# RG-LRU gates behind three projections, an eviction without the parameters, and layer norms as two fused VectorE operations a tile

## The chip, the core and the metric

The kernel runs on one core of one Trainium2 chip. A core has TensorE (PE; its weight loads are listed as PEld), VectorE (DVE), ScalarE (ACT), GpSimd (POOL) and the queue engine SyncE (SP), and 16 DMA engines. The engines run their own instruction streams in order and wait for one another on semaphores. The metric is device time in microseconds (us) of one launch, as a median over runs; lower is better. TensorE's clock is granted at one of two levels, 1.2 and 2.4 GHz; the profile shows it as a share of the higher one (1.0 or 0.5).

## The reference, cut to what matters

One inference step of a decoder of two layers over 512 prompt tokens and 8 sample tokens (520 rows of 1024 values), in fp32. Each layer:

```
proj = x @ w_in                         # 3584 columns: xa ga qb fb vb gb qc kc vc gc
u  = conv4(xa) + conv_b                 # RG-LRU: causal convolution with 4 taps
r  = sigmoid(u @ w_r + b_r); i = sigmoid(u @ w_i + b_i)
a  = exp(8 r logsigmoid(lambda)); b = sqrt(1 - a^2) * i * u
ya = scan(h = a h + b) * gelu(ga)
yb = HGRN2(qb, fb, vb, gb); yc = retention(qc, kc, vc, gc)
x  = layernorm(alpha x + [ya yb yc] @ w_out, ln1_g, ln1_b)
x  = layernorm(alpha x + moe(x),             ln2_g, ln2_b)   # 16 experts, top 2 of one group
layernorm(x, g, b) = (x - mean) * rsqrt(var + 1e-5) * g + b  # over 1024 values
```

## The kernel before

All engines' programs are written by hand, with every semaphore. Weights come in units of 512 KB. SP loads a unit into one of the slots of `raw`; in the mixer GpSimd splits a unit into a high and a low part (`mixer_parts`, a TENSOR_SCALAR on L473 and a TENSOR_TENSOR on L475), for which it waits until PE has used the unit four before it (`m_used`). The first four units of a layer are split by ACT and DVE instead. PE multiplies each split unit in three products (`project`; one projection of 256 columns is two units, L582 for column-major and L590 for token-major results). The results lie in PSUM in two quads of four banks, which all engines take in turn: `turn()` on each engine counts the same sequence, and `quad_free` says when the quad is free again.

The order of a layer's mixer on PE: the transposes of x (L566), the projections xa, ga, fb, qb, then the two gate products of the RG-LRU (L609), which wait for `u_ready` (DVE's convolution, L1448 and L1450), then vb, gb, the transposes of the final states (L618), and the seven level products of HGRN2 (L638), retention, and the output projection (L784). ACT takes the results out of PSUM in the same order (`part()`): xa on L974 to L976, behind a wait for `params_ready`; ga as a gelu (L981); fb as two sigmoids (L983, L984); qb as a silu (L989); then the gates' sigmoids (L998), tanh (L1003) and exp (L1005), after which it signals `tanh_a`. Then it copies vb (L1010), and takes the square root (L1016) that DVE's chain needs, which goes back to DVE as `sqrt_a`.

DVE works out the small parameters of a layer from loaded vectors (L1403 to L1437; a ladder of eight pairs of 128x2 operations on L1426 and L1428 is most of it) and signals `params_ready`. Then follow the convolution, and behind `tanh_a` the RG-LRU's chain: L1457 to L1465, the HGRN2 gate's values L1470 to L1473, then behind `sqrt_a` L1475, the scans L1478, the states and y (L1479 to L1487), which releases PE's L618. L1494 to L1501 prepare HGRN2, and L1509 takes PE's first level product.

The first layer norm: DVE aggregates the statistics of the five row tiles (tile 4 has 8 rows), ACT takes the square root for all five (L1184), DVE inverts it and forms -mean/std, ACT normalizes each tile (L1188, one ACTIVATE with scale and bias), and gain and bias are applied by DVE in two TENSOR_TENSORs a tile (`gain`, L1737 and L1739), for tile 3 by GpSimd (L504, L506). PE then transposes the tiles (L804) and forms the router's logits (L795) behind tile 3's transposes.

The second layer norm runs tile by tile in the order 4, 0, 1, 2, 3: ACT scales the first gathered expert row (`scale_first`, L1223), DVE adds both rows (`add_rows`, L1868 and L1870), takes statistics (L1955, L1957), ACT takes the root and normalizes (`scale_tile`, L1230 and L1232), and DVE applies `gain` of a tile behind the statistics of the next:

```
for i, t in enumerate(TAIL_ORDER + (None,)):
    if t is not None:
        scale_first(t, done)                 # ACT
    if i > 0:
        scale_tile(TAIL_ORDER[i - 1], i - 1)
```

so that ACT waits for the rows of the second tile before it takes the first tile's root.

Of the kernel before, what the change touches and what calls it, by code (L numbers as in the profile page):

```python
# [7 lines left out]
P = 128  # L8
# [38 lines left out]
NORM_ORDER = (0, 3, 1, 2, 4)  # L47
GPSIMD_TILE = 3
VECTOR_TILES = [t for t in range(TILES) if t != GPSIMD_TILE]

# [71 lines left out]
def rows_of(t):  # L122
    return P if t < TILES - 1 else DEC_BATCH


def build_program(nc, A, O):
# [6 lines left out]
    with ctx:  # L133
# [33 lines left out]
        lnrs = sb("lnrs", [P, TILES, 2])  # L167
# [75 lines left out]
        def z(off, *dims):  # L243
# [50 lines left out]
          y_high y_low mv_ready std_ready lnrs_ready ln_scaled ln_loaded ln1_done ln1_done_g x1T_ps x1T_sb lgT_ps lgT_sb  # L294
          lg_ps mask_ready pos_ps routed first_high first_low
          blanked rows_out xt_ps xe_high xe_low silu_done h_done ht_ps ht_high ht_low
          ye_sb out_rows got_scaled combined ln2_scaled out_done""".split()
# [24 lines left out]

        def tile_done(name, layers, t):

            if t == GPSIMD_TILE:
                return s[name + "_g"], layers + 1
            return s[name], layers * (TILES - 1) + (t if t < GPSIMD_TILE else t - 1) + 1

# [137 lines left out]
        def _(pool):  # L466
# [20 lines left out]
            for l in range(DEPTH):  # L487
# [13 lines left out]
                xt = x[:, GPSIMD_TILE, :]  # L501
                pool.wait_ge(s["ln_loaded"], l * 64 + 32)
                pool.wait_ge(s["ln_scaled"], l * TILES + NORM_ORDER.index(GPSIMD_TILE) + 1)
# [34 lines left out]
        def _(pe):  # L538
            pe.wait_ge(s["ident_loaded"], 32)
            for l in range(DEPTH):  # L540
# [57 lines left out]
                for part in ("xa", "ga", "fb", "qb"):  # L598
                    project(False)


                pe.wait_ge(s["u_ready"], l + 1)
                for gate in range(2):
# [7 lines left out]
                    op.then_inc(s["gates_ps"], 1)  # L611
                project(True)
# [186 lines left out]
                for t in range(TILES):  # L799
                    r = rows_of(t)  # L800
                    pe.wait_ge(*tile_done("ln1_done", l, t))
# [118 lines left out]
        def _(act):  # L920
# [14 lines left out]
            for l in range(DEPTH):  # L935
# [37 lines left out]
                act.wait_ge(s["params_ready"], l + 1)  # L973
# [14 lines left out]
                b, q4 = part()  # L988
                nc.scalar.activation(quad4(b_q), q4, ACT.Silu)  # L989
                act.drain()  # L990
                act.sem_inc(s["q_silu"], 1)
                act.sem_inc(quad_free[b // 4], 1)

# [13 lines left out]
                act.sem_inc(s["tanh_a"], 1)  # L1007

# [176 lines left out]
                act.wait_ge(s["lnrs_ready"], l * (TILES + 1) + 1)  # L1185
                for t in NORM_ORDER:
                    r = rows_of(t)
                    nc.scalar.activation(x[0:r, t, :], x[0:r, t, :], ACT.Identity, bias=lnrs[0:r, t, 1:2],  # L1188
                                         scale=lnrs[0:r, t, 0:1]).then_inc(s["ln_scaled"], 1)
                for t in range(TILES):  # L1190
                    r = rows_of(t)
                    b = turn()
                    act.wait_ge(*tile_done("ln1_done", l, t))
# [32 lines left out]
                def scale_tile(t, i):  # L1226
# [4 lines left out]
                    act.wait_ge(s["lnrs_ready"], l * (TILES + 1) + i + 2)  # L1231
                    nc.scalar.activation(x[0:r, t, :], x[0:r, t, :], ACT.Identity, bias=lnrs[0:r, t, 1:2],  # L1232
                                         scale=lnrs[0:r, t, 0:1]).then_inc(s["ln2_scaled"], 1)
# [90 lines left out]
                for i, t in enumerate(TAIL_ORDER + (None,)):  # L1324
                    if t is not None:
                        scale_first(t, done)
                    if i > 0:
                        scale_tile(TAIL_ORDER[i - 1], i - 1)
# [15 lines left out]
        def _(dve):  # L1344
# [32 lines left out]
            for l in range(DEPTH):  # L1377
# [75 lines left out]
                turns[0] += 4  # L1453
                turns[0] += 2
# [266 lines left out]
                def norm_stats():  # L1721
                    dve.drain()
                    for t in range(TILES):
                        r = rows_of(t)
                        V.bn_aggr(mv[0:r, t, :], stats[0:r, t, 0:24])
                    dve.drain()
                    dve.sem_inc(s["mv_ready"], 1)
                    dve.wait_ge(s["std_ready"], l * (TILES + 1) + 1)
                    V.reciprocal(lnrs[:, :, 0], lnrs[:, :, 0])
                    dve.drain()  # L1730
                    STT(lnrs[:, :, 1], mv[:, :, 0], -1.0, lnrs[:, :, 0], ALU.mult, ALU.mult)
                    dve.drain()
                    dve.sem_inc(s["lnrs_ready"], 1)

                def gain(t, gb):
                    r = rows_of(t)
                    TT(x[0:r, t, :], x[0:r, t, :], gb[0:r, 0, :], ALU.mult)  # L1737
                    dve.drain()
                    TT(x[0:r, t, :], x[0:r, t, :], gb[0:r, 1, :], ALU.add)  # L1739
                    dve.drain()  # L1740

                norm_stats()
                dve.wait_ge(s["ln_loaded"], l * 64 + 32)
                for t in VECTOR_TILES:
                    dve.wait_ge(s["ln_scaled"], l * TILES + NORM_ORDER.index(t) + 1)
                    gain(t, lngb1)
                    dve.sem_inc(s["ln1_done"], 1)
# [249 lines left out]
```

## Time and profile before

| | |
|---|---|
| median of 3 runs | 1702.54 us (1695.67 to 1703.29) |
| the profiled execution | 1705.9 us, span of the trace 1704.0 us |
| mean granted TensorE clock | 0.852 |
| PE busy | 1328.0 us, 78% of the span |
| DVE busy | 1044.7 us, 61% |
| ACT busy | 746.5 us, 44% |
| POOL busy | 323.9 us, 19% |
| moved by DMA | 321.50 MB |

A busy share is a mean over stages with different limits: the expert stages of the two layers (from about 506 to 810 us and 1346 to 1650 us) are one thing, the mixers, norms and routing between them another. What one edit is worth has to be read in its own stage. Times are from the start of the span; layer 0 ends at about 865 us.

### The profile page before, as it was taken

Reading aid. Unit: us, or ns where it says so; the run is one execution under the profiler, and the core shown is the slowest. Engines: PE = TensorE matmul, PEld = TensorE weight load, DVE = VectorE, ACT = ScalarE, POOL = GpSimd, SP = SyncE. Lnnn points to the kernel's source line nnn. Section 1 sums busy time; section 2 is a strip of 40 time slices with the busy share of each in tenths; the row PEclk is TensorE's granted clock in tenths of the full one; section 3 lists DMA queues with packets and bytes.
Section 4 is the critical chain, followed back from the end, with each engine's and each line's share of the span. In section 5 each row is a group of like instructions: output and inputs, shape, how many; then the busy total and the mean of one; then the engine's idle time right before and its main releaser. Section 6 shows DMA issues by size and latency. Waiting matters only on the chain.

```text
span 1704.0 us, 23141 instructions
## 1 busy us (share of the span) xinstructions
PE 1328.0 (78%) x8114; PEld 1158.6 (68%) x8114; DVE 1044.7 (61%) x1268; ACT 746.5 (44%) x804; POOL 323.9 (19%) x190
## 2 busy tenths in 40 slices
PE   7668989979419999999059589898783399999960
PEld 7667879769318777777059588787772387777750
DVE  3487260642538888887653953525425388888857
ACT  2231211210328888887423312121102488888853
POOL 1530152602120000000215313344111200000010
PEclk9885888969759999999569768798896699999995
DMA  7740131323068999998502201222220699999943
GB/s 192 239 136 2 52 112 53 99 61 116 1 223 323 386 375 396 389 393 290 188 19 82 63 25 32 83 87 65 78 99 18 246 374 392 394 397 392 393 162 120
DMA packets 169948, 321.50 MB, mean 189 GB/s; under 512 B 42968, under 2 KB 106128, under 8 KB 169744
## 3 DMA queue, kind: packets, MB, share of 16 engines
q1 hardware_dynamic: 126128, 248.37, 40.2%
q10 hardware_dynamic: 38624, 53.30, 9.0%
q0 software_dynamic: 5120, 18.81, 2.8%
q8 instruction: 48, 0.79, 0.2%
q14 instruction: 28, 0.23, 0.0%
HBM read 278.16 MB, written 42.31 MB: 188 GB/s over the span
## 4 chain that ended last, share of the span: by engine, by line
PE 46%; DVE 22%; issue 12%; ACT 8%; DVEq 4%; DMA 3%; ACTq 2%; SPq 2%; POOL 1%; POOLq 0%
PE ps L582 12%; PE ps L889 8%; PE ps L784 6%; DVE ws L1881 4%; PE ps L866 4%; PE ps L590 3%; ACT ws L1242 2%; DVE ws_more L1881 2%; PE ps L638 2%; PE ps L730 2%; SPq L383 1%; DVE x L1739 1%; DVE x L1737 1%; DMA xd<-x,di 1%; PE ps L848 1%
## 5 line engine op out<-in xcount | busy, mean ns | idle before, releaser
L582 PE MATMUL ps<-xsT,ws 128*128 128x260 f32 x2112 | 273.1, 294 | 23.8 <-ACTq L977 13.9
L582 PEld LDWEIGHTS ps<-xsT,ws 128*128 128x128 f32 x2112 | 270.4, 200 | 26.2 <-ACTq L977 14.1
L866 PE MATMUL ps<-ws,XeT 128*128 128x512 f32 x1152 | 276.3, 396 | 1.5 <-DVE XeT L1887 1.5
L866 PEld LDWEIGHTS ps<-ws,XeT 128*128 128x128 f32 x1152 | 215.4, 189 | 48.0 <-issue 2.3
L475 POOL TENSOR_TENSOR ws<-raw,ws 128x1024 fp32r<-128x1024 f32 x64 | 163.6, 2556 | 11.8 <-issue 2.9
L1881 DVE TENSOR_TENSOR ws<-raw,ws 128x1024 fp32r<-128x1024 f32 x128 | 152.0, 1220 | 19.0 <-ACT ws L1242 18.7
L473 POOL TENSOR_SCALAR ws<-raw 128x1024 fp32r<-128x1024 f32 x64 | 81.6, 1275 | 371.9 <-issue 346.4
L1242 ACT ACTIVATE ws<-raw 128x1024 fp32r<-128x1024 f32 x128 | 129.0, 1055 | 19.2 <-PE ps L889 15.6
L784 PE MATMUL ps<-ws,xsT 128*128 128x256 f32 (+1 forms) x960 | 121.0, 290 | 10.6 <-DVE xsT L1702 10.6
L784 PEld LDWEIGHTS ps<-ws,xsT 128*128 128x128 f32 (+1 forms) x960 | 114.6, 178 | 16.8 <-issue 11.1
L523 POOL DMA_INDIRECT yb<-yd,do x4 | 3.5, 872 | 641.7 <-DMA yd<-yb 641.1
L1881 DVE TENSOR_TENSOR ws<-raw_a,ws 128x1024 fp32r<-128x1024 f32 x96 | 111.9, 1216 | 3.3 <-ACT ws L1242 3.0
L1242 ACT ACTIVATE ws<-raw_a 128x1024 fp32r<-128x1024 f32 x96 | 98.7, 1058 | 13.2 <-PE ps L866 13.2
L889 PE MATMUL ps<-ws,hT 128*128 128x512 f32 x384 | 95.8, 399 | 0.0
L889 PE MATMUL ps<-ws_more,hT 128*128 128x512 f32 x384 | 94.8, 396 | 0.0
L866 PE MATMUL ps<-ws_more,XeT 128*128 128x512 f32 x384 | 94.6, 395 | 0.0
L590 PE MATMUL ps<-ws,xsT 128*128 128x256 f32 (+1 forms) x720 | 87.1, 282 | 4.4 <-DVEq L1623 3.6
L1887 DVE TENSOR_TENSOR XeT<-ps,XeT 128x1024 fp32r<-128x1024 f32 x32 | 39.1, 1220 | 81.7 <-ACT XeT L1255 81.7
L590 PEld LDWEIGHTS ps<-ws,xsT 128*128 128x128 f32 (+1 forms) x720 | 81.6, 169 | 10.1 <-DVEq L1623 4.4
L848 PE MATMUL ps<-tab,Xe 128*128 128x128 f32 x256 | 36.8, 293 | 64.7 <-DMA Xe<-xd 64.7
L889 PEld LDWEIGHTS ps<-ws_more,hT 128*128 128x128 f32 x384 | 72.2, 188 | 17.1
L866 PEld LDWEIGHTS ps<-ws_more,XeT 128*128 128x128 f32 x384 | 72.2, 188 | 16.9
(349 smaller groups left out, 2044.9 us busy)
## 6 DMA issues: line engine op xcount, KB each, us to landing
raw<-in_exp_w_up SPq DMA_DIRECT2D x96, 512.0 KB, 8.5
raw<-in_exp_w_gate SPq DMA_DIRECT2D x64, 512.0 KB, 8.4
raw<-in_w_in SPq DMA_DIRECT2D x56, 512.0 KB, 4.1
raw_b<-in_exp_w_gate SPq DMA_DIRECT2D x48, 512.0 KB, 8.7
raw_a<-in_exp_w_down SPq DMA_DIRECT2D x48, 512.0 KB, 5.1
raw_b<-in_exp_w_down SPq DMA_DIRECT2D x48, 512.0 KB, 7.6
raw_a<-in_exp_w_up SPq DMA_DIRECT2D x32, 512.0 KB, 8.5
raw<-in_exp_w_down SPq DMA_DIRECT2D x32, 512.0 KB, 8.6
```

What stands on the lines that cost most here:

```text
L473: nc.gpsimd.tensor_scalar(dst[0], raw[:, slot, :], 1.0, 0.0, ALU.mult, ALU.add)
L475: nc.gpsimd.tensor_tensor(dst[1], raw[:, slot, :], dst[0].bitcast(f32), ALU.subtract).then_inc(s["m_low"], 1)
L582: op = nc.tensor.matmul(ps[:, b + 2 * c + th, 0:HALF], w[a][:, k, c * P:(c + 1) * P], xsT[:, bb, 4 * half + k, th * HALF:(th + 1) * HALF], ...
L590: op = nc.tensor.matmul(ps[0:r, b + t % 4, 256 * (t // 4):256 * (t // 4) + 256], xsT[:, bb, 4 * half + k, t * P:t * P + r], w[a][:, k, :], ...
L638: op = nc.tensor.matmul(ps[:, b + 2 * (h % 2) + t // 2, at:at + w], kk[pr, c, sl], q, start=True, stop=True, skip_group_check=True)
L784: op = nc.tensor.matmul(ps[0:r, b + t % 4, 256 * (t // 4):256 * (t // 4) + 256], ysT[:, bb, 4 * half + k, t * P:t * P + r], w[a][:, k, :], ...
L848: op = nc.tensor.transpose(ps[:, 2 * e + k // 4, (k % 4) * P:(k % 4) * P + SLOTS], rows[:, k, :], ident)
L866: op = nc.tensor.matmul(ps[:, 2 * e + m, :], XeT[:, bb, e, 2 * q + kk, :], w[a][:, kk, :], start=q + kk + i3 == 0, stop=q == 3 and kk == 1 ...
L889: op = nc.tensor.matmul(ps[:, 4 + 2 * e + half, :], hT[:, e, bb, q, :], expert_split(k0, a)[:, half * 512:half * 512 + 512], start=q + i3 ...
L1242: nc.scalar.activation(expert_split(k, 0), expert_raw(k), ACT.Copy).then_inc(s["w_high"], 1)
L1881: TT(expert_split(k, 1), expert_raw(k), expert_split(k, 0).bitcast(f32), ALU.subtract)\
L1887: TT(XeT[:, 1, e].rearrange("p k c -> p (k c)"), ps[:, 2 * e:2 * e + 2, :].rearrange("p b c -> p (b c)"), XeT[:, 0, e].rearrange("p k c -> ...
```

## The change

The RG-LRU gates move one projection ahead on PE and on ACT: behind xa, ga and fb, and in front of qb. The wait for `params_ready` moves on ACT from the eviction of xa to the gates. In both norms ACT no longer normalizes and GpSimd no longer takes part. DVE does a tile in two SCALAR_TENSOR_TENSORs: `centre`, (x - mean) * gain, and `finish`, times 1/std plus bias. ACT still takes the root, in the second norm now directly behind `scale_first` of the same tile (`deviation`). The order of tiles in the first norm becomes 0 to 4.

```diff
@@ PE
-                for part in ("xa", "ga", "fb", "qb"):
+                for part in ("xa", "ga", "fb"):
                     project(False)
                 pe.wait_ge(s["u_ready"], l + 1)
...
                     op.then_inc(s["gates_ps"], 1)
+                project(False)
                 project(True)
@@ ACT
                 b, q4 = part()
-                act.wait_ge(s["params_ready"], l + 1)
                 nc.scalar.activation(a_x[:, :, 3:3 + HALF], pv[:, :, 0, :], ACT.Copy)
...
-                b, q4 = part()
-                nc.scalar.activation(quad4(b_q), q4, ACT.Silu)
...
+                act.wait_ge(s["params_ready"], l + 1)
                 for gate, dst in enumerate((a_r, a_i)):
...
                 act.sem_inc(s["tanh_a"], 1)
+                b, q4 = part()
+                nc.scalar.activation(quad4(b_q), q4, ACT.Silu)
...
-                act.wait_ge(s["lnrs_ready"], l * (TILES + 1) + 1)
-                for t in NORM_ORDER:
-                    nc.scalar.activation(x[0:r, t, :], x[0:r, t, :], ACT.Identity, bias=lnrs[0:r, t, 1:2],
-                                         scale=lnrs[0:r, t, 0:1]).then_inc(s["ln_scaled"], 1)
...
-                for i, t in enumerate(TAIL_ORDER + (None,)):
...
+                for i, t in enumerate(TAIL_ORDER):
+                    scale_first(t, done)
+                    deviation(t, i)
@@ POOL
-                nc.gpsimd.tensor_tensor(xt, xt, lngb1[:, 0, :], ALU.mult)
-                pool.drain()
-                nc.gpsimd.tensor_tensor(xt, xt, lngb1[:, 1, :], ALU.add).then_inc(s["ln1_done_g"], 1)
@@ DVE
+                def centre(t, gb):
+                    r = rows_of(t)
+                    STT(x[0:r, t, :], x[0:r, t, :], mv[0:r, t, 0:1], gb[0:r, 0, :], ALU.subtract, ALU.mult)
+                def finish(t, gb, done):
+                    r = rows_of(t)
+                    STT(x[0:r, t, :], x[0:r, t, :], lnrs[0:r, t, 0:1], gb[0:r, 1, :], ALU.mult, ALU.add).then_inc(s[done], 1)
...
+                centre(0, lngb1)
+                dve.wait_ge(s["std_ready"], l * (TILES + 1) + 1)
+                V.reciprocal(lnrs[:, :, 0], lnrs[:, :, 0])
+                dve.drain()
+                for i, t in enumerate(NORM_ORDER):
+                    if i:
+                        centre(t, lngb1)
+                        dve.drain()
+                    finish(t, lngb1, "ln1_done")
...
+                for i, t in enumerate(TAIL_ORDER):
+                    r = rows_of(t)
+                    add_rows(t, i, done)
...
+                    dve.sem_inc(s["mv_ready"], 1)
+                    centre(t, lngb2)
+                    dve.drain()
+                    dve.wait_ge(s["std_ready"], l * (TILES + 1) + i + 2)
+                    V.reciprocal(lnrs[0:r, t, 0:1], lnrs[0:r, t, 0:1])
+                    dve.drain()
+                    finish(t, lngb2, "x_tile_ready")
```

## Rows read from the trace of the kernel before

**Rows 1.** Windows: span, busy us (count) by engine, clock, DMA share, GB/s

```profile
core 0: us, PE busy (x) PEld busy (x) DVE busy (x) ACT busy (x) POOL busy (x), PEclk, DMA share, GB/s
...
58.00:62.00 4.00, 4.00 (x28) 4.00 (x28) 3.85 (x10) 1.96 (x2) 0.00 (x0) 0.77 0.79 281
...
506.00:810.00 304.00, 292.07 (x1344) 239.22 (x1344) 253.03 (x234) 251.32 (x264) 0.00 (x0) 0.99 0.95 359
```

**Rows 2.** Chain that ended last, front of layer 0: start, us, engine and work

```profile
55.02 0.60 ACT mixer L974
```

**Rows 3.** Timeline, front of layer 0: start, us, work, [idle before and releaser]

```profile
40.29 2.40 POOL L475 TENSOR_TENSOR ws<-raw,ws 128x1024 fp32r<-128x1024 f32 x1 [0.51 <-DMA raw<-in_w_in]
40.37 2.34 DVE L1426 TENSOR_TENSOR lamt<-lamt 128x2 f32<-128x2 f32 x1
...
53.28 0.16 DVE L1426 TENSOR_TENSOR lamt<-lamt 128x2 f32<-128x2 f32 x1
...
56.26 24.78 PE L582 MATMUL ps<-xsT,ws 128*128 128x260 f32 x192 [13.91 <-ACTq L977]
56.32 1.40 DVE L1448 TENSOR_SCALAR mixer<-mixer,convw,convb 128x512 f32<-128x512 f32 x4 [1.42 <-ACTq L978]
...
57.79 5.21 DVE L1450 SCALAR_TENSOR_TENSOR mixer<-mixer,convw 128x512 f32<-128x512 f32 x12
...
64.03 1.05 POOL L473 TENSOR_SCALAR ws<-raw 128x1024 fp32r<-128x1024 f32 x1 [10.85 <-issue]
```

**Rows 4.** Timeline of layer 0, from the gates to the first level product

```profile
80.87 3.67 PE L609 MATMUL ps<-mixer,gw 128*128 128x260 f32 x16
...
84.92 14.41 PE L590 MATMUL ps<-ws,xsT 128*128 128x256 f32 x120 [0.38 <-ACTq L1000]
...
102.10 1.07 ACT L1016 ACTIVATE mixer<-mixer 128x1040 f32<-128x1040 f32 x1
...
106.94 3.42 DVE L1475 TENSOR_TENSOR mixer<-mixer 128x1040 f32<-128x1040 f32 x1
...
117.77 0.58 PE L618 MATMUL ps<-tab,outst 128*20 128x128 f32 x2 [6.99 <-DVEq L1488]
...
121.85 2.29 DVE L1509 TENSOR_TENSOR mixer<-ps,tab 128x2048 f32<-128x2048 f32 x1
```

**Rows 5.** Timeline, the same stage of layer 1

```profile
875.38 47.73 PE L582 MATMUL ps<-xsT,ws 128*128 128x260 f32 x384 [2.40 <-DVEq L1392]
...
893.74 11.09 DVE L1450 SCALAR_TENSOR_TENSOR mixer<-mixer,convw 128x512 f32<-128x512 f32 x12
...
964.20 2.29 DVE L1509 TENSOR_TENSOR mixer<-ps,tab 128x2048 f32<-128x2048 f32 x1 [0.39 <-PE ps L638]
```

**Rows 6.** Timeline, first norm of layer 0

```profile
434.99 0.30 ACT L1184 ACTIVATE lnrs<-mv,eps 128x5 f32<-128x5 f32 x1 [59.24 <-DVEq L1726]
...
438.48 3.29 DVE L1739 TENSOR_TENSOR x<-x,mixer 128x1024 f32<-128x1024 f32 x1
...
449.19 3.46 PE L804 MATMUL ps<-tab,x 128*128 128x128 f32 x16 [0.71 <-DVEq L1740]
...
452.59 3.68 PE L795 MATMUL ps<-mixer,rw 128*16 128x260 f32 x16
```

**Rows 7.** Timeline, second norm of layer 0

```profile
827.31 1.15 ACT L1223 ACTIVATE raw_a<-raw_a,weight 128x1024 f32<-128x1024 f32 x1 [7.00 <-DMA raw_a<-yd,do]
...
830.68 1.28 DVE L1868 SCALAR_TENSOR_TENSOR x<-x,keep_x,raw_a 128x1024 f32<-128x1024 f32 x1 [0.20 <-issue]
...
853.56 1.28 DVE L1868 SCALAR_TENSOR_TENSOR x<-x,keep_x,Xe 128x1024 f32<-128x1024 f32 x1 [0.19 <-issue]
...
860.86 0.16 DVE L1969 SCALAR_TENSOR_TENSOR lnrs<-mv,lnrs 128x1 f32<-128x1 f32 x1
...
863.65 1.23 DVE L1739 TENSOR_TENSOR x<-x,lngb 128x1024 f32<-128x1024 f32 x1
```

**Rows 8.** Timeline, second norm of layer 1

```profile
1665.62 1.28 DVE L1868 SCALAR_TENSOR_TENSOR x<-x,keep_x,raw_a 128x1024 f32<-128x1024 f32 x1 [0.21 <-issue]
...
1699.10 1.23 DVE L1739 TENSOR_TENSOR x<-x,lngb 128x1024 f32<-128x1024 f32 x1
```

More of the change, by code:

```diff
@@ L45 @@
 CAPACITY = PASSES * SLOTS
-NORM_ORDER = (0, 3, 1, 2, 4)
-GPSIMD_TILE = 3
-VECTOR_TILES = [t for t in range(TILES) if t != GPSIMD_TILE]
+NORM_ORDER = (0, 1, 2, 3, 4)
 GATE_DONE, UP_DONE, DOWN_DONE = [4, 12], [8, 16], [20, 24]
@@ L293, in build_program @@
           cds_ps cs_ready co_ps co_sb cmean_ps cd_ready csq_sb cvar_ps cvar_sqrt y_c cs_out cs_in
[L294 removed]
+          y_high y_low mv_ready std_ready  ln_loaded ln1_done x1T_ps x1T_sb lgT_ps lgT_sb
           lg_ps mask_ready pos_ps routed first_high first_low
           blanked rows_out xt_ps xe_high xe_low silu_done h_done ht_ps ht_high ht_low
[L297 removed]
+          ye_sb out_rows got_scaled combined out_done""".split()
         s = {}
@@ L1007, in _ @@
                 act.sem_inc(s["tanh_a"], 1)
+                b, q4 = part()
+                nc.scalar.activation(quad4(b_q), q4, ACT.Silu)
+                act.drain()
+                act.sem_inc(s["q_silu"], 1)
+                act.sem_inc(quad_free[b // 4], 1)
                 b, q4 = part()
@@ L1719, in _ @@
                     column_stats(cc, 4)
[L1721 to L1733, printed above, removed]
@@ new lines, in finish @@
+                def finish(t, gb, done):
+                    r = rows_of(t)
+                    STT(x[0:r, t, :], x[0:r, t, :], lnrs[0:r, t, 0:1], gb[0:r, 1, :], ALU.mult, ALU.add).then_inc(s[done], 1)
+                dve.drain()
+                for t in range(TILES):
+                    r = rows_of(t)
+                    V.bn_aggr(mv[0:r, t, :], stats[0:r, t, 0:24])
+                dve.drain()
+                dve.sem_inc(s["mv_ready"], 1)
+                dve.wait_ge(s["ln_loaded"], l * 64 + 32)
@@ L1949, in _ @@
                 dve.wait_ge(s["ln_loaded"], l * 64 + 64)
[L1950 to L1971 removed]
+                for i, t in enumerate(TAIL_ORDER):
+                    r = rows_of(t)
+                    add_rows(t, i, done)
+                    for h in range(2):
+                        V.bn_stats(stats[0:r, t, 6 * h:6 * h + 6], x[0:r, t, h * 512:(h + 1) * 512])
+                    dve.drain()
+                    V.bn_aggr(mv[0:r, t, :], stats[0:r, t, 0:12])
+                    dve.drain()
+                    dve.sem_inc(s["mv_ready"], 1)
+                    centre(t, lngb2)
+                    dve.drain()
+                    dve.wait_ge(s["std_ready"], l * (TILES + 1) + i + 2)
+                    V.reciprocal(lnrs[0:r, t, 0:1], lnrs[0:r, t, 0:1])
+                    dve.drain()
+                    finish(t, lngb2, "x_tile_ready")
 _IN = ["x_prompt", "x_sample", "state_rglru_h", "state_conv", "state_hgrn", "state_ret", "w_in", "conv_w", "conv_b",
```

61 lines of the change are left out of this document (5 added, 56 removed).

## The prediction

> **What bounds the kernel now.** I read the windows by stage first. In the expert stage PE is busy for 292 of 304 us with DMA at 0.95 [rows 1]; the change does not touch it, but it starts when the work before it ends. So what counts is the length of the chain outside that stage, and I followed the chain of waits through the three places that are edited.
>
> In the front of layer 0 the chain runs from the parameters' last load through DVE's ladder of tiny operations to ACT's eviction of xa at 55.02 [rows 2]. Only then does PE go on: it stood still for 13.91 us before fb and qb [rows 3]. The ladder is slow because GpSimd splits weights at the same time: a 128x2 operation that elsewhere takes 0.16 us took 2.34, for as long as GpSimd's TENSOR_TENSOR of 2.40 ran [rows 3]. Later in both layers the chain goes from the gates over ACT to DVE and back to PE's L618, which waited 6.99 us for DVE [rows 4]. In both norms DVE sets the pace, with one pass over ACT in each tile's path [rows 6 to 8].
>
> **Gates, layer 0.** Without its wait xa is evicted before ga is done, and PE can go on with fb when GpSimd has split the fifth unit, at 40.29 + 2.40 = 42.7 [rows 3]. A projection takes 47.73 / 4 = 11.9 us at full clock [rows 5], so fb ends at 54.6. Then PE meets the gates, and these wait for `u_ready`: the stall moves, it does not go. What is late next is DVE. At 53.28, when GpSimd had finished the first four units that it splits in this layer, DVE had 55.0 - 53.3 = 1.7 us of parameters left, and the convolution is 1.40 + 5.21, with gaps 6.7 [rows 2, 3]. Undisturbed, `u_ready` would come at 53.3 + 1.7 + 6.7 = 61.7. But GpSimd's next unit, which started only at 64.03 before since it needs a unit that PE had not used [rows 3], is now free by about 49, and the one after it by 54.6: both fall on DVE's parameters and convolution. In layer 1 the same twelve operations took 11.09 us instead of 5.21 beside the splits of two units [rows 3, 5], so 2.9 us a unit; two cost 5.9, and `u_ready` is at 67.5. The Trainium skill (SBUF — State Buffer, section SBUF: two separate sides) says that a DVE operation with two SBUF inputs and a GpSimd operation that reads SBUF exclude each other for a whole instruction, and the loser blocks fully. By that rule the two units cost their own length, an estimated 6.9 us, and `u_ready` would be at 68.6; the stretched 0.16 us operation agrees with it.
>
> After 13 us of idling PE starts at the low clock: from its restart at 56.26 the window up to 62 has a mean of 0.77, so low until about 59.9, 3.6 us [rows 1, 3]. The gates' 16 products take 3.67 us at the full clock, 0.23 each [rows 4]; eight of them at twice that and eight at 0.23 are about 5.6 us. Gates to 73.1, qb 11.9 to 85.0: vb starts where it started before, at 84.92 [rows 4]. PE itself gains nothing in layer 0.
>
> DVE does. ACT's root comes 0.1 + 1.3 + 1.4 + 1.07 after vb's end, V = 84.92 + 14.41 = 99.3, that is at 103.2 (102.10 + 1.07) [rows 4], since ACT copies vb first. Before, DVE then still had L1470 to L1473 to do and began L1475 at 106.94; now `tanh_a` comes about 13 us earlier, all that is done while DVE waits for the root, and L1475 starts at V + 4.0 = 103.3. From there to L618 it was 117.77 - 106.94 = 10.8 us, of which L1475 itself lost 3.42 - 1.23 = 2.2 to GpSimd; now 8.6, so L618 at 111.9, gain 5.9 [rows 4] (1.23 is what a TENSOR_TENSOR of that size takes alone [rows 7]). From L618 to L1509 it was 4.1 us. GpSimd's split after gb's end now falls there instead of earlier, and costs up to 2.40 + 1.05 = 3.45 [rows 3]: gain between 2.4 and 5.9. I take 4.5. If GpSimd did not get in the way of the convolution, V would come 5.8 earlier, and the gain would be near 11; if the gates started later than 68, it would fall one for one.
>
> **Gates, layer 1.** PE runs the four projections without a break [rows 5], and the convolution ends at 893.74 + 11.09 = 904.8, before fb's end at 875.38 + 35.8 = 911.2: no new stall. PE's work up to V is the same, only in another order, so V stays, and the rest is as in layer 0 (L1509 stood at 964.20): 2.4 to 5.9, I take 4.5. Removing the wait for the parameters gives nothing here.
>
> **First norm.** The statistics are there at 434.99 [rows 6]. A fused operation on 128x1024 with a per-partition scalar takes 1.28 us as L1868 does [rows 7]; subtract with multiply is not in the trace, and I take the same. `centre` of tile 0 ends at 436.3 with the root hidden behind it, the reciprocal takes 0.25 with its drain, `finish` ends at 437.9; each further tile costs 2.56, so tile 3 is ready at 445.6. Before, tile 0 alone was held to 438.48 + 3.29 = 441.8 by GpSimd's share [rows 6]. PE transposes two tiles in 3.46 us, one in under 2.0, and starts the logits at 447.6 instead of 452.59 [rows 6]: gain 5.0, and in layer 1 the same. Bounds: 4.0, if the transposes run at the low clock and their evictions queue up, to 6.5, if PE, which waits less, keeps the high clock.
>
> **Second norm.** A tile's period on DVE was (853.56 - 830.68) / 3 = 7.63 us [rows 7]. Two TENSOR_TENSORs of 1.23 become two fused operations of 1.28; the small L1969 with its drains goes, which I put at 0.35: 7.3. Start: ACT's first root no longer stands behind the second tile's rows, which landed at 827.31. Tile 4 is finished by then, and tile 0 starts when its first row is scaled, at 827.31 + 1.15 + 0.1 = 828.55 instead of 830.68: 2.1 [rows 7]. End: the last tile took 863.65 + 1.23 - 853.56 = 11.3, because ACT's pass and the gain followed at the end; now 7.3. So 2.1 + 3 x 0.33 + 4.0 = 7.1 in layer 0. In layer 1 tile 0 could not start before 1665.6 [rows 8], since tile 4's two operations now come first; the end was 1700.33, and is 1665.6 + 4 x 7.3 = 1694.8: 5.5. Bounds: 5 to 8 and 4.5 to 6.5.
>
> GpSimd's removed work was in front of nothing but its wait for the routing. ACT's table loads and the earlier silu of qb are hidden behind PE's projections; uncovered, one load would cost 1.3.
>
> **Sum.** 4.5 + 4.5 + 2 x 5.0 + 7.1 + 5.5 = 31.6. The profiled execution took 1705.9, 1.9 more than its span and 3.4 more than the median shown, so 1674.3 on its scale and **1670.9** on the median's.
>
> **Rivals.**
> - The gates' move gives nothing: the vacated wait comes back in full before the gates, or the split behind gb takes all of DVE's lead. For it: vb's start does not move by my own sum. Against: L1470 to L1473 leave the chain in both layers. The norms alone are 22.6: 1680. Chance 0.12.
> - GpSimd does not disturb the convolution: `u_ready` at 61.7, layer 0 gains 5.9 + 5.8, layer 1 5.9; 17.6 + 22.6 = 40: 1662. For it: the following unit's data might land late. Against: layer 1's 11.09. Chance 0.10.
> - The gain ahead of the expert stages is lost in them: DMA is at 0.95 there, and if weights could not start earlier, 9 + 10 would go, and 12.6 stay: 1690. Against: PE's 292 of 304, and loads that are released by the splits. Chance 0.04.
> - Slower: the fused form is dear. Eight such operations stand on each norm's path, 32 in all; 31.6 / 32 = 0.99, so from 2.27 us each the change loses. At 3.29, the longest 128x1024 operation of rows 6, they would cost 64 more: 1735. Against: L1868 at 1.28 has the same operands, and the 3.29 had GpSimd beside it, which is gone. Chance 0.03.
>
> **How the numbers follow.** My forecast (a gain of 24 to 40, 1662 to 1679) has 0.70, and the last 0.01 is for no change at all. The lows of all parts are 2.4 x 2 + 8 + 9.5 = 22.3, the highs 11.7 + 5.9 + 13 + 14.5 = 45.1: 1657 to 1680. The runs of before spread over 7.6 us, so I give the range 1657 to 1684; it leaves out the third and the fourth rival and the edges. Half a per cent (8.5 us) is about what a measurement of this kernel can tell from no change: faster 0.95, same 0.02, slower 0.03.
>
> **What would show it.** PE's pause of 13.9 us before fb gone, and one of some 13 between fb and the gates; the convolution in layer 0 stretched by two splits; L1475 starting within 0.2 us of ACT's root; L618 waiting about 1 us instead of 7; fused operations of 1.28 us, 2.56 a tile in the first norm; logits 12.6 us after the statistics instead of 17.6; a period of 7.3 in the second. I am wrong if `u_ready` in layer 0 comes after 70, if a fused operation is over 1.5 us, or if the splits meet DVE elsewhere than I placed them.

## The result and the profile after

The changed kernel took **1682.55 us** (median of 4 runs, 1675.9 to 1682.82) and the kernel before 1702.84 on the same chip: a ratio of 0.988 [0.985, 0.991]. Predicted were 1670.9 us and a range of 1657 to 1684. So the direction was right and the time lies in the range, but the gain is 20.3 us and not 31.6.

The profiled execution took 1682.52 us with a span of 1680.7, against 1705.9 and 1704.0 before. First the front of layer 0, DVE and GpSimd together (timeline; it answers to [rows 3]):

```profile
52.99 1.05 POOL L465 TENSOR_SCALAR ws<-raw 128x1024 fp32r<-128x1024 f32 x1
...
54.19 2.34 POOL L467 TENSOR_TENSOR ws<-raw,ws 128x1024 fp32r<-128x1024 f32 x1
54.37 2.18 DVE L1402 TENSOR_TENSOR lamt<-lamt 128x2 f32<-128x2 f32 x1
...
56.50 1.05 POOL L465 TENSOR_SCALAR ws<-raw 128x1024 fp32r<-128x1024 f32 x1
...
57.70 2.34 POOL L467 TENSOR_TENSOR ws<-raw,ws 128x1024 fp32r<-128x1024 f32 x1
57.72 2.34 DVE L1407 TENSOR_SCALAR lamt<-lam 128x2 f32<-128x2 f32 x1
...
60.60 1.40 DVE L1424 TENSOR_SCALAR mixer<-mixer,convw,convb 128x512 f32<-128x512 f32 x4
62.09 5.22 DVE L1426 SCALAR_TENSOR_TENSOR mixer<-mixer,convw 128x512 f32<-128x512 f32 x12
```

Two more splits now run at 53 to 60, and both hold DVE's tiny operations, 2.2 to 2.3 us for what takes 0.16 alone. The convolution itself runs undisturbed behind them. PE's side of the same stretch:

```profile
42.47 11.77 PE L568 MATMUL ps<-xsT,ws 128*128 128x260 f32 x96 [1.13 <-POOL ws L467]
67.39 5.48 PE L594 MATMUL ps<-mixer,gw 128*128 128x260 f32 x16 [13.15 <-DVEq L1427]
```

PE's pause of 13.91 us before fb is down to 1.13, and a pause of 13.15 stands before the gates instead. The stage from vb to the first level product (it answers to [rows 4]), and its end in layer 1 (to [rows 5]):

```profile
84.23 14.35 PE L576 MATMUL ps<-ws,xsT 128*128 128x256 f32 x120
...
98.61 1.03 ACT L996 ACTIVATE mixer<-ps 128x1024 f32<-128x1024 f32 x1 [13.14 <-PE ps L576]
...
101.35 1.08 ACT L1002 ACTIVATE mixer<-mixer 128x1040 f32<-128x1040 f32 x1
...
102.45 1.24 DVE L1450 TENSOR_TENSOR mixer<-mixer 128x1040 f32<-128x1040 f32 x1 [9.00 <-ACT mixer L1002]
...
111.17 0.38 PE L604 MATMUL ps<-tab,outst 128*20 128x128 f32 x2 [1.07 <-DVEq L1463]
...
112.06 2.59 POOL L467 TENSOR_TENSOR ws<-raw,ws 128x1024 fp32r<-128x1024 f32 x1 [0.16 <-issue]
112.38 2.83 DVE L1470 TENSOR_SCALAR mixer<-mixer 128x1040 f32<-128x1040 f32 x1
...
117.93 2.29 DVE L1484 TENSOR_TENSOR mixer<-ps,tab 128x2048 f32<-128x2048 f32 x1
...
944.90 2.29 DVE L1484 TENSOR_TENSOR mixer<-ps,tab 128x2048 f32<-128x2048 f32 x1
```

DVE waits 9.00 us for ACT's root, which stands behind the copy of vb; L604 waits 1.07 instead of 6.99; GpSimd's split falls on L1470. The first norm of both layers on PE and, for tile 0 and tile 3, on DVE (it answers to [rows 6]; L1699 is `centre`, L1704 `finish`):

```profile
429.30 1.28 DVE L1699 SCALAR_TENSOR_TENSOR x<-x,mv,mixer 128x1024 f32<-128x1024 f32 x1
...
430.78 1.28 DVE L1704 SCALAR_TENSOR_TENSOR x<-x,lnrs,mixer 128x1024 f32<-128x1024 f32 x1
...
438.45 1.28 DVE L1704 SCALAR_TENSOR_TENSOR x<-x,lnrs,mixer 128x1024 f32<-128x1024 f32 x1
439.88 1.94 PE L790 MATMUL ps<-tab,x 128*128 128x128 f32 x8 [1.49 <-DVE x L1704]
441.75 4.25 PE L781 MATMUL ps<-mixer,rw 128*16 128x260 f32 x16
...
447.08 3.67 PE L781 MATMUL ps<-mixer,rw 128*16 128x260 f32 x16 [0.49 <-ACTq L1178]
...
1271.69 5.69 PE L781 MATMUL ps<-mixer,rw 128*16 128x260 f32 x16
```

The logits of the first half start 441.75 - 429.30 = 12.5 us after the first `centre`, but they take 4.25 and 5.69 us where the second ones take 3.67. The second norm, first operation of each 128-row tile in layer 0, and the last operation in both layers (it answers to [rows 7, 8]):

```profile
821.07 1.28 DVE L1842 SCALAR_TENSOR_TENSOR x<-x,keep_x,raw_a 128x1024 f32<-128x1024 f32 x1 [0.76 <-ACT raw_a L1204]
...
828.27 1.28 DVE L1842 SCALAR_TENSOR_TENSOR x<-x,keep_x,raw_a 128x1024 f32<-128x1024 f32 x1
...
842.66 1.28 DVE L1842 SCALAR_TENSOR_TENSOR x<-x,keep_x,Xe 128x1024 f32<-128x1024 f32 x1
...
848.66 1.28 DVE L1704 SCALAR_TENSOR_TENSOR x<-x,lnrs,lngb 128x1024 f32<-128x1024 f32 x1
...
1674.77 1.29 DVE L1704 SCALAR_TENSOR_TENSOR x<-x,lnrs,lngb 128x1024 f32<-128x1024 f32 x1
```

The period of a tile is (842.66 - 821.07) / 3 = 7.20 us, and nothing follows behind the last tile.

To see where the time went I cut each profiled span at the same rows, five columns for layer 0 and five for layer 1. The cuts are at the start of the rows named, and for norm 1 at the end of one: **front**, to the first level product's sum (L1484, before L1509); **middle**, to the last sum of the output projection; **norm 1**, to the end of the second logits; **experts**, routing included, to the last eviction of the experts' outputs; **norm 2**, to the next projection's first product, or in layer 1 to the end. The rows below the first two are the experiments of the next section, with their median time.

| us | front | middle | norm 1 | experts | norm 2 | front | middle | norm 1 | experts | norm 2 | span | median |
|---|---|---|---|---|---|---|---|---|---|---|---|---|
| before | 121.8 | 308.9 | 30.3 | 347.7 | 66.7 | 88.8 | 306.2 | 30.3 | 348.1 | 55.2 | 1704.0 | 1702.8 |
| after | 117.9 | 307.0 | 25.8 | 350.5 | 58.0 | 85.7 | 309.7 | 27.6 | 348.1 | 50.5 | 1680.7 | 1682.6 |
| gates_only | 117.3 | 305.5 | 31.4 | 349.7 | 66.6 | 85.1 | 305.8 | 30.4 | 348.1 | 55.2 | 1695.1 | 1689.4 |
| norm1_only | 121.2 | 309.2 | 25.9 | 349.5 | 66.1 | 88.8 | 305.9 | 26.2 | 349.4 | 55.2 | 1697.2 | 1699.2 |
| norm2_only | 121.4 | 305.9 | 30.3 | 348.9 | 57.1 | 89.5 | 300.1 | 30.3 | 348.7 | 50.3 | 1682.7 | 1684.3 |
| after_again | 117.3 | 301.2 | 25.8 | 350.3 | 58.0 | 85.7 | 309.5 | 26.0 | 350.2 | 50.5 | 1674.4 | 1678.2 |
| hold_unit8 | 110.8 | 304.0 | 25.8 | 350.6 | 57.8 | 85.7 | 309.6 | 27.6 | 348.0 | 50.5 | 1670.4 | 1672.9 |
| root_first | 112.2 | 301.3 | 25.8 | 350.5 | 57.8 | 81.3 | 303.8 | 26.0 | 350.2 | 50.5 | 1659.4 | 1665.2 |
| hold_root | 107.1 | 308.4 | 25.9 | 350.6 | 58.1 | 81.1 | 303.7 | 27.7 | 348.6 | 50.5 | 1661.7 | 1658.2 |
| norm1_warm | 116.8 | 303.7 | 24.3 | 351.3 | 57.1 | 86.3 | 306.8 | 24.6 | 350.9 | 50.5 | 1672.5 | 1674.3 |
| norm1_again | 121.7 | 306.5 | 25.9 | 349.3 | 66.0 | 88.9 | 309.6 | 26.1 | 349.6 | 55.2 | 1698.7 | 1700.1 |
| no_norm1 | 116.9 | 300.2 | 30.3 | 348.7 | 56.3 | 86.6 | 300.5 | 30.4 | 347.4 | 50.2 | 1667.4 | 1672.8 |
| before_again | 120.9 | 305.9 | 30.3 | 347.7 | 66.9 | 88.8 | 306.1 | 30.3 | 347.0 | 55.5 | 1699.3 | 1702.2 |
| hold_root_warm | 107.7 | 305.9 | 24.3 | 351.3 | 56.9 | 82.0 | 308.4 | 24.6 | 351.0 | 50.5 | 1662.5 | 1658.3 |

Two things are to be seen. The edited stages repeat within 2 us from kernel to kernel. The middle, which no edit touches, varies between 300 and 310, in both layers and in both kernels.

### The profile page after: what moved, and what is told of

Its sections match the earlier page's. It is cut to its first block, busy times and chain, and to the rows that moved or that the text cites. A ratio compares the mean times of both kernels' runs of the same rounds, so it can differ in the third digit from the quotient of the medians.

```text
span 1680.7 us, 23071 instructions
## 1 busy us (share of the span) xinstructions
PE 1333.7 (79%) x8114; PEld 1155.9 (69%) x8114; DVE 1044.7 (62%) x1260; ACT 720.7 (43%) x782; POOL 314.6 (19%) x186
## 4 chain that ended last, share of the span: by engine, by line
PE 60%; DVE 16%; issue 7%; DVEq 5%; ACT 5%; DMA 3%; SPq 2%; POOL 1%; ACTq 1%; POOLq 0%
PE ps L852 14%; PE ps L568 12%; PE ps L875 8%; PE ps L770 6%; PE ps L576 5%; DVE ws L1855 3%; PE ps L834 2%; SPq L375 2%; PE ps L716 1%; PE ps L624 1%; DMA xd<-x,di 1%; POOL xd L499 1%; PE ps L781 1%; ACT ws L1220 1%; DVEq L1843 1%
## 5 line engine op out<-in xcount | busy, mean ns | idle before, releaser
L852 PE MATMUL ps<-ws,XeT 128*128 128x512 f32 x1152 | 281.1, 399 | 1.6 <-DVE XeT L1861 1.6
L568 PEld LDWEIGHTS ps<-xsT,ws 128*128 128x128 f32 x2112 | 266.7, 196 | 13.6 <-issue 5.6
L1855 DVE TENSOR_TENSOR ws<-raw_a,ws 128x1024 fp32r<-128x1024 f32 x96 | 111.9, 1217 | 3.6 <-ACT ws L1220 3.6
```

What stands on the lines that cost most here:

```text
L568: op = nc.tensor.matmul(ps[:, b + 2 * c + th, 0:HALF], w[a][:, k, c * P:(c + 1) * P], xsT[:, bb, 4 * half + k, th * HALF:(th + 1) * HALF], ...
L852: op = nc.tensor.matmul(ps[:, 2 * e + m, :], XeT[:, bb, e, 2 * q + kk, :], w[a][:, kk, :], start=q + kk + i3 == 0, stop=q == 3 and kk == 1 ...
L1855: TT(expert_split(k, 1), expert_raw(k), expert_split(k, 0).bitcast(f32), ALU.subtract)\
```

## The experiments

Two theories stood at the start. A: every part pays in its own stage, and the shortfall comes from stages that were not edited, by TensorE's clock. B: what the gates gain ahead is given back later in the mixer.

**One part at a time.** Each of the three parts was made alone on the kernel before, and the full change was run again as after_again. The short diffs:

```
gates_only  PE:  project fb, then gates, then qb     ACT: xa evicted without params_ready, silu of qb behind tanh
norm1_only  DVE: centre, finish per tile; ACT scaling pass and GpSimd's tile removed
norm2_only  DVE: add_rows, centre, finish per tile; ACT: scale_first, deviation only
```

> Only the gates' move and the eviction without the parameters; both norms as before. Theory A (every part pays in its own stage, what is missing was lost in stages that nobody edited): the way to the first HGRN2 level product is 3.9 us shorter in layer 0 and 3.1 in layer 1, as in the changed kernel, the time 7 us lower, some 1696. Theory B (the lead of the gates is given back in the rest of the mixer, which took 3.5 us longer in layer 1 of the changed kernel): 3 us lower or less, 1700, with the rest of the mixer longer by as much as the front is shorter.

> Only the first norm in two fused operations. Theory A: from the last output projection to the second logits 4.5 us shorter in layer 0 and 2.8 in layer 1 as in the changed kernel, up to 5 in each where TensorE has the high clock again by the time of the logits; 7 to 10 us lower, some 1694. Theory B does not differ here. If fused operations cost more beside something else, they would be over 1.28 us.

> Only the second norm in two fused operations, with the root directly behind the first scaled row. Theory A: a period of 7.2 us a tile instead of 7.6, from the end of the experts to the next layer's first projection 8 to 9 us shorter, at the end 4.7 shorter; 13 us lower, some 1690. Theory B: the same or more, since it has to carry most of the change's 20 us together with the first norm.

> The changed kernel unaltered, for its spread. Theory A: the edited stages repeat within 0.5 us of the first profile (3.9, 4.5, 8.7, 3.1, 2.8, 4.7), and the stages that were not edited (the rest of the mixer, which was 2.0 shorter in layer 0 and 3.5 longer in layer 1, and the experts, 2.6 longer in layer 0) come out differently from one profile to the next. Theory B: the rest of the mixer in layer 1 is again some 3.5 us longer than before.

The kernel before took 1700.14 us on this chip. The ratios: gates_only 0.995 [0.993, 0.998], norm1_only 1.000 [0.998, 1.001], norm2_only 0.991 [0.989, 0.992], after_again 0.988 [0.986, 0.990]. In the table each part shortens its own stages by what it shortens them in the full change. gates_only's middle is not longer than before's (305.5 and 305.8 against 308.9 and 306.2), so B falls, although its sign for after_again came (the middle of layer 1 was 309.5 again): what makes that stage long is not the gates. The times that A gave did not come: 1689.4 for 1696, 1699.2 for 1694, 1684.3 for 1690. And after_again's stages repeat within 0.5 us but for the front of layer 0 (0.6) and the first norm of layer 1 (26.0 us for 27.6). The surprise is norm1_only: 4.4 and 4.2 us shorter in its stages, nothing in the time.

**Holding GpSimd back.** The prediction put 5.9 us on two splits that fall on DVE's front. Here GpSimd starts the first of them only when the convolution has ended:

```diff
+                    if k == 8:
+                        wait_apart(pool, s["u_ready"], l + 1)
```

> The changed kernel, with one wait more: GpSimd holds back the split of its fifth unit (the ninth of the mixer) until u_ready, in each layer. My theory is that two splits, at 52.99 and 56.50 in layer 0, are what holds DVE's parameters and convolution, as the prediction priced them (5.9 us). Then in layer 0 no operation of the ladder takes 2 us any longer after 53, the gates start at 61.5 to 62.5 instead of 67.4, vb starts 5 to 6 us earlier than 84.2, and the front of layer 0 (117.9 us to the first level product's sum) is 4.5 to 6 us shorter; layer 1 does not change, since its convolution ends ahead of the fifth unit's split. About 5 us less in all than the changed kernel's 1678 to 1682. Rival: the parameters' own loads and dependencies hold DVE, the stretched operations are only a symptom; then the gates stay within 1 us of 67.4 and the held splits make vb late, so that the time rises by up to 6 us.

DVE in the front of layer 0 of this kernel:

```profile
51.58 0.17 DVE L1406 TENSOR_SCALAR lamt<-lamt 128x2 f32<-128x2 f32 x1
51.82 0.16 DVE L1404 TENSOR_TENSOR lamt<-lamt 128x2 f32<-128x2 f32 x1
...
54.58 5.22 DVE L1428 SCALAR_TENSOR_TENSOR mixer<-mixer,convw 128x512 f32<-128x512 f32 x12
```

From 51.3 us on, where the fourth split ends, no tiny operation is stretched any longer; the gates start at 59.88 instead of 67.39, vb at 77.11 instead of 84.23, and the front is 7.1 us shorter. Of this 1.8 us are an earlier start of GpSimd's splits in this execution (its fourth ended at 51.24, in the changed kernel at 53.02). From that end to `u_ready` it is 54.58 + 5.22 - 51.24 = 8.6 us here and 62.09 + 5.22 - 53.02 = 14.3 in the changed kernel: two splits cost 5.7 us. The gates came earlier than I had expected by this start. The time: 1672.94, a ratio of 0.983 [0.980, 0.986] to the kernel before, which took 1699.37 on this chip (the next three kernels ran on it too).

**The root ahead of the copy of vb.** The prediction left DVE waiting for a root that ACT takes behind its copy of vb:

```diff
+                act.wait_ge(s["ratio_ready"], l + 1)
+                nc.scalar.activation(a_t[:], a_t[:], ACT.Sqrt).then_inc(s["sqrt_a"], 1)
                 b, q4 = part()
                 nc.scalar.activation(b_v[:, 0:4, :]
...
-                act.wait_ge(s["ratio_ready"], l + 1)
-                nc.scalar.activation(a_t[:], a_t[:], ACT.Sqrt).then_inc(s["sqrt_a"], 1)
```

> The changed kernel, with ACT's root taken ahead of its copy of vb instead of behind it; nothing else moves. My theory is that vb's end, by way of this copy, sets the start of the recurrence on DVE (L1450 waited 9.00 us for the root in both layers). Then L1450 starts 7.5 to 9 us earlier against vb's end, PE's first small product L604 no longer waits for DVE (1.07 and 1.10 us), L1470 and L1476 are done before gb's end, and each layer's front is 3 to 5 us shorter: 6 to 10 us in all from the changed kernel's 1678 to 1682. Rival: the level products need PE's gb and ACT's work behind it in any case, and DVE's earlier work only waits there; then L604 moves by its 1.1 us at most, and the time by about 2 us in all.

Layer 0 of this kernel (the root's line is L996 here):

```profile
88.89 1.08 ACT L996 ACTIVATE mixer<-mixer 128x1040 f32<-128x1040 f32 x1 [2.85 <-DVEq L1441]
...
92.14 3.42 DVE L1450 TENSOR_TENSOR mixer<-mixer 128x1040 f32<-128x1040 f32 x1
...
108.71 0.38 PE L604 MATMUL ps<-tab,outst 128*20 128x128 f32 x2
...
112.20 2.29 DVE L1484 TENSOR_TENSOR mixer<-ps,tab 128x2048 f32<-128x2048 f32 x1 [2.46 <-PE ps L624]
```

L1450 starts 9.1 us after vb's start (83.00) instead of 18.2 and no longer waits, though it now runs beside a split and takes 3.42 us instead of 1.24; L604 does not wait for DVE, and at the end DVE waits for PE instead. The fronts are 5.7 and 4.4 us shorter, where the theory had 3 to 5 each. The time, 1665.23 or 0.980 [0.978, 0.983], is better than these 10 us; the two middles of its profile were 301.3 and 303.8.

**Both.**

> The changed kernel with both of these edits: the held split and the root ahead of the copy of vb. By my theory they add, since one moves PE's order of events in layer 0 (5 us) and the other takes DVE's recurrence out of the path behind vb (3 to 5 us a layer): front of layer 0 shorter by 8 to 11 us, that of layer 1 by 3 to 5, and 11 to 16 us less than the changed kernel's 1678 to 1682 in all, 1664 to 1670. Rival: what is gained ahead of the level products is lost again in the rest of the mixer or in the experts; then the fronts are shorter by as much, the later stages are longer by as much, and the time stays within 4 us of the changed kernel's.

The fronts are 10.8 and 4.6 us shorter than in the changed kernel, so they add. The time is 1658.23 us, 0.975 [0.972, 0.977]: 2.5% less than before, about twice the gain of the change, and below the 1664 to 1670 that were expected (its five runs: 1654.8 to 1663.5; the profiled one was the slowest).

**PE kept busy in the first norm.** In the first norm PE comes out of a pause at the low clock. This kernel adds useless transposes to the changed kernel:

```diff
+                    b = turn(apart=True)
+                    for k in range((40, 6, 6, 6, 0)[t]):
+                        nc.tensor.transpose(ps[:, b + 3, 0:P], ident[:, :], ident[:, :])
                     pe.wait_ge(s["ln1_done"], l * TILES + NORM_ORDER.index(t) + 1)
-                    b = turn(apart=True)
```

> The changed kernel, with useless work on PE in the first norm: 40 transposes of the identity into an unused bank while PE waits for the first tile, and 6 behind each of the first three tiles' own transposes. My theory is that the first norm gave 4.5 and 2.8 us in its stage instead of the 5.0 each that I had put down because PE stands still there and comes back at the low clock: its logits took 4.25 and 5.69 us and its transposes 1.94 where 3.67 and 1.06 appear at the high clock. Then with PE kept busy the granted clock between tile 0 and the second logits is 0.9 or more in both layers, each tile's transposes take 1.1, both logits 3.7, and the stage takes 24 to 25 us in both layers (before: 25.8 and 27.6): 1.3 and 2.6 us less, some 3 to 4 us in all. Rival: DVE's cadence of 2.56 a tile sets the stage, PE's clock does not matter or does not answer to this work; then the stage stays at 25.8 and 27.6, or gets longer by the useless work that is in the way.

Windows over the first norm of layer 0 (busy us and count by engine, then clock, DMA share, GB/s), from 5.0 us behind the last sum of the output projection, in the changed kernel:

```profile
430.00:435.00 5.00, 2.17 (x9) 1.83 (x10) 4.83 (x6) 0.75 (x1) 0.00 (x0) 0.50 0.00 0
435.00:440.00 5.00, 2.66 (x17) 2.25 (x17) 4.85 (x5) 2.32 (x3) 0.00 (x0) 0.84 0.00 0
440.00:444.00 4.00, 4.00 (x16) 2.33 (x17) 2.19 (x2) 1.02 (x1) 0.00 (x0) 0.63 0.00 0
```

and the same stretch of the one that keeps PE busy, which comes 4.4 us earlier and where the logits run at 436.37 and 1262.66, 3.68 us both times:

```profile
425.60:430.60 5.00, 2.92 (x16) 2.69 (x17) 4.83 (x6) 1.03 (x1) 0.00 (x0) 0.77 0.00 0
430.60:435.60 5.00, 4.07 (x30) 3.59 (x29) 4.85 (x5) 2.05 (x2) 0.00 (x0) 0.89 0.00 0
435.60:439.60 4.00, 4.00 (x23) 2.07 (x22) 2.15 (x2) 1.02 (x1) 0.00 (x0) 1.00 0.00 0
```

The stages are 24.3 and 24.6 us long instead of 25.8 and 27.6, as expected: it was the clock, although the first tiles' transposes still ran at the low level (0.77 and 0.89 where 0.9 or more was expected). But routing and experts are longer by 0.9 and 2.8, and the time is 1674.30, 0.985 [0.982, 0.987], which the intervals do not tell from after_again's.

**Where the first norm's gain goes.** Three more runs: norm1_again repeats norm1_only, no_norm1 is the changed kernel without this part, before_again is the kernel before as one more build; and hold_root_warm joins the three edits above.

> The kernel before with the change of the first norm alone, once more. In its first comparison it was shorter by 4.4 and 4.2 us in its two stages, and its time was the same (1699.2 against 1700.1). Over single runs of one kernel the time goes with the mean granted clock (runs of before: 1686.3 us at 0.865, 1704.8 at 0.852, about 10 us for each 0.01), and these runs had a mean of 0.851 where those of before had 0.856. Theory: the gain of the stage is real, and what takes it away is TensorE's clock in stages that were not edited; then the two stages are again 25.5 to 26.5 us long, the time lies within 3 us of a line of 10 us per 0.01 of clock that is 5 us under that of before, and the mean clock decides where on it: 1698 to 1700 if it is 0.851 again, 1692 to 1695 if it is 0.856. Rival: the first norm's gain is lost by a mechanism, a wait for a transfer in the stages behind it; then routing and experts together are longer by 4 us or more in one layer, and the time is that of before at the same clock.

> The changed kernel without the change of the first norm: gates and second norm only. Theory: the parts add in their stages, so the first norm's stages are 30 to 31.5 us again, the other edited stages those of the changed kernel within 0.7 us, and at the same mean clock the time is 5 to 8 us above the changed kernel's (1678 to 1682 at 0.857 to 0.860), 1683 to 1690. Rival: the first norm is worth nothing beside the other parts as it was alone; then the time is within 2 us of the changed kernel's at the same clock.

> The kernel before, unchanged, as a kernel of its own: how far two builds of the same instructions differ. Expected: no difference beyond 0.3 per cent, 1697 to 1703, edited stages within 0.7 us of those of the kernel before (121.9, 30.3, 66.7, 88.8, 30.3, 55.2), and the stages of the middle of the mixer anywhere between 300 and 310 us, at a granted clock that goes with their length. If instead this one too is 5 us away from before at the same mean clock, then comparisons of a few us here say nothing.

> The changed kernel with all three edits that paid: the held split, the root ahead of the copy of vb, and PE kept busy in the first norm. Theory: they lie in different stages and add. Fronts as with the first two (107.1 and 81.1 us), first norms as with the third (24.3 and 24.6), so some 4.5 us less than the two alone at the same mean clock, 1652 to 1658. Rival: what PE's useless work gives in the first norm it takes back in a lower clock later; then the first norms are as short, the other stages longer, and the time stays at 1655 to 1663 like the two alone.

The kernel before took 1700.98 on this chip. before_again is 1.001 [0.999, 1.003], so two builds agree (in its profile all edited stages lie within 0.3 us of before's, but the front of layer 0, which is 0.9 shorter). norm1_again is 0.998 [0.996, 1.001]: nothing again in the time. Its theory stands all the same: a line through the 56 single runs of before (11.7 us for each 0.01 of mean clock) has norm1_only 6.0 and norm1_again 6.4 us under it, and their runs had a mean clock of 0.851 and 0.852 where before's had 0.855 to 0.856. This is a reading over single runs, an estimate, and not an experiment. The rival's sign, 4 us more in routing and experts of one layer, did not come: they are 1.5 and 1.6 longer.

no_norm1 took 1672.76, 0.986 [0.983, 0.989]: without the first norm's part the change is at least as fast as with it. My theory had 1683 to 1690 for it and falls, at an equal clock too, since by the same line no_norm1 and after_again lie 15.8 and 16.0 us under before; the rival, that this part is worth nothing beside the others, stands. Why the part brings its gain at an equal clock when it is alone, and not beside the others, is open. hold_root_warm took 1658.30, as hold_root: the useless work shortens its stage and gives nothing, here too.

The table holds two places where the gain goes. First, routing and experts. The mean of the first norm is 30.4 us in the ten stages with its old form and 26.3 in the fourteen with the new one (without the useless work), 4.1 less. From the output projection's end to the experts' end it is 378.6 and 375.9 (377.3 to 381.1, and 375.2 to 376.5): of 4.1 us 2.7 stay. In the four stages with the useless work the norm is another 1.8 shorter, and 0.4 of it stay. The expert stage of layer 0, its first 5 us and all but the first 60, before:

```profile
510.71:515.71 5.00, 5.00 (x22) 4.12 (x23) 3.30 (x3) 3.62 (x4) 0.00 (x0) 1.00 0.01 3
...
570.70:808.72 238.02, 228.73 (x1058) 187.00 (x1056) 201.41 (x187) 196.05 (x208) 0.00 (x0) 1.00 0.98 372
```

and after:

```profile
500.63:505.63 5.00, 5.00 (x14) 4.01 (x15) 2.18 (x2) 2.21 (x3) 0.00 (x0) 0.63 0.00 0
...
560.63:801.22 240.59, 233.12 (x1068) 188.72 (x1066) 203.65 (x189) 198.24 (x208) 0.00 (x0) 1.00 0.98 372
```

In the first 5 us PE is busy throughout in both, but it does 14 products instead of 22, at a granted clock of 0.63 instead of 1.00, while next to nothing is transferred (a DMA share of 0.00 and 0.01). PE comes out of a pause of 32 us here and starts at the low level. In eight of the 28 stages of the table (five with the old norm, three with the new) the traces have the clock's rise 3.0 to 4.4 us behind the first transposes of the experts' rows, and the first hundred products take 23.6 to 23.9 us. In the other twenty (five with the old norm, fifteen with the new) it rises 7.8 to 9.5 us behind them, and they take 25.2 to 26.2. So the shorter norm lets the experts begin 4.0 of its 4.1 us earlier, but the clock mostly does not rise earlier with it. In the means the first hundred products cost 0.7 of the 1.4 us that are lost; with the useless work they cost 0.9 of the 1.4 lost there. Another 0.5 of the first loss falls behind the first hundred products, and why is open: DMA is at 0.98 in the rest of the stage and PE is busy for 96 and 97% of it, in both kernels, and no run took one of them away.

Second, the middle. The same instructions in layer 1, 140 to 180 us after the first level product, after:

```profile
1084.90:1094.90 10.00, 10.00 (x63) 10.00 (x62) 0.00 (x0) 1.10 (x2) 0.00 (x0) 0.66 0.26 78
...
1089.30 14.28 PE L568 MATMUL ps<-xsT,ws 128*128 128x260 f32 x96
...
1107.13 13.34 PE L568 MATMUL ps<-xsT,ws 128*128 128x260 f32 x96 [1.80 <-DVEq L1598]
```

and in no_norm1 (the line is L582 there):

```profile
1078.80:1088.80 10.00, 10.00 (x87) 10.00 (x87) 0.00 (x0) 1.10 (x2) 0.00 (x0) 1.00 0.41 118
...
1081.75 11.70 PE L582 MATMUL ps<-xsT,ws 128*128 128x260 f32 x96
...
1097.00 11.72 PE L582 MATMUL ps<-xsT,ws 128*128 128x260 f32 x96 [1.80 <-DVEq L1618]
```

The same 96 products take 14.28 or 11.70 us, at a granted clock of 0.66 or 1.00. From the eight products just behind the pause to the end of vc's products it is 1124.02 + 14.45 - 1065.39 = 73.1 us after and 1112.28 + 14.36 - 1059.49 = 67.1 in no_norm1: 6 us. PE's pauses in between are equally long in both (3.31, 1.80 and 1.80), so this is the clock. Over all 28 stages the length goes with it: the middles of 300.1 to 300.5 us had a mean granted clock of 0.84 to 0.85, those of 309.5 to 309.7 had 0.81. Which form comes depends on the execution too: before_again's single runs go from 1696.1 us at a mean clock of 0.859 to 1704.9 at 0.850, no_norm1's from 1669.4 at 0.869 to 1682.0 at 0.859.

## Why the prediction was right and where it was off

Between the two profiled executions the table gives, against the sum of the prediction:

| term | predicted | in its stages |
|---|---|---|
| gates, layers 0 and 1 | 4.5 + 4.5 | 3.9 + 3.1 |
| first norm | 5.0 + 5.0 | 4.5 + 2.8 |
| second norm | 7.1 + 5.5 | 8.7 + 4.7 |
| stages not edited | 0 | -4.4 |
| sum | 31.6 | 23.3 |

The last 3.4 us of the miss are the scale: the profiled execution of before lay 3.4 above the median that was shown, that of the changed kernel lies on its median. The gain of 20.3 us is below the 22.3 that the lows of all parts sum to, and the time is outside the 1662 to 1679 that had the chance of 0.70: the range holds it only by the margin that was added for the scatter of the runs.

- **Gates, layer 0: right.** `u_ready` was put at 67.5 and the gates started at 67.39; vb at 85.0, and it was 84.23; L1475 (now L1450) at 103.3, and it was 102.45; L618 (now L604) at 111.9, and it was 111.17. The stretching hit the parameters and not the convolution, as the timeline shows, so the sign that was named for it did not come; but it cost about the 5.9 us that were summed (5.7 by hold_unit8). That price was taken from the convolution of layer 1, and nothing had shown that tiny operations lose as much: here the number is in part luck. By the rule of the Trainium skill (SBUF — State Buffer, section SBUF: two separate sides) the two splits' own length is lost, an estimated 6.9: the tiny operations, which last as long as the split beside them, agree with it; the loss itself was 1.2 us smaller. The last step, from L604 to L1484, took 6.8 us instead of 4.1: the split behind gb cost 2.7, most of it at L1470, inside the 3.45 that were allowed.
- **Gates, layer 1: right in kind,** no new stall, and 3.1 us for 4.5, inside the bounds of 2.4 to 5.9.
- **Fused operations: right.** 1.28 us each, 2.56 a tile; the rival that they are dear is gone.
- **First norm: the term that was mis-sized.** The start of the logits was right: 12.6 us after the statistics in the prediction, and 441.75 - 429.23 = 12.5 behind ACT's root in layer 0. The step that failed is that the stage behind it keeps its length: PE, idle for 7.28 us before tile 0, ran transposes and logits at the low clock (4.25 and 5.69 us for 3.67), which norm1_warm shows. The low bound of 4.0 allowed the low clock to the transposes but not to the logits, and layer 1, with 2.8, lies below it. And what is won in this stage is worth less than its length: the time shows nothing of it. Of the rivals the third (a gain ahead of the experts is lost in them, chance 0.04) came true for a third of this part, but not by its mechanism: it named the transfers, and it is TensorE's clock at the start of the experts. The rest is missing in the times alone: there it goes with the runs' lower mean clock, and the middle is where the table shows the clock to scatter. Why kernels with the new first norm fall so often on the longer form of it (layer 1: 303.7 to 309.7 in nine, 300.1 to 306.2 in five) is open; layer 0's middle, which lies ahead of the norm, scatters over 300.2 to 309.2 without such a cause.
- **Second norm: right.** The period was put at 7.3 and is 7.20; the end falls away as worked out. In layer 0 the stage gave 8.7, above the bound of 8: DVE's part is 2.1 + 5.3 = 7.4, near the 7.1 of the forecast, and 1.2 more came behind the last tile, where PE's transposes for the next layer started 0.4 us after DVE instead of 1.6. In layer 1 DVE ended 5.6 earlier, and the way from there to the end of the span took 4.6 us instead of 3.7. With 13.4 us in its stages it is the larger part of the gain, and 0.991 alone.
- **Stages not edited: left out of the sum.** Their 4.4 us here are the middle (1.9 shorter in layer 0, 3.5 longer in layer 1) and the experts of layer 0 (2.8 longer, of which 1.9 in the first hundred products, by the late clock).

The table also shows what the change left: DVE's wait of 9.00 us for the root and the splits on DVE's front. Both stood in the working as costs, and both could be taken away: hold_root is 20 us below after_again (1658.23 against 1678.19, on two chips), of which the fronts show 15.4 beside the changed kernel.

## What to carry to other kernels

When a stall is moved, look up which engine's work is now free to start early and what it will lie on: holding two splits back took 5.7 us off the path, more than the 3.9 that the reorder which released them had brought. Put a short operation that others wait for ahead of an eviction that nobody waits for yet. Where PE pauses between two stages, price a gain in the first by the sum of both, and look at the granted clock at the start of the second: here it mostly did not rise earlier when the work came earlier. Where PE's clock scatters, go by the edited stages of several profiles and not by one time.

## What was not expected of the hardware

- The same 96 products take 11.70 or 14.28 us in a stage that no edit touches, and the length of that stage moved between 300 and 310 us over fourteen kernels, with the granted clock. That is more than two of the three parts of this change bring.
- Useless work on PE raised the granted clock over the first norm of layer 0 from 0.50, 0.84 and 0.63 to 0.77, 0.89 and 1.00, and took 1.5 and 2.9 us out of the stage in the two layers.
- After PE's pause ahead of the experts the clock rose 3.0 to 4.4 us behind PE's first work in eight stages and 7.8 to 9.5 in twenty, for the same instructions; the first hundred products took 23.6 to 23.9 us or 25.2 to 26.2.
